# Moving half a projection slab beside the index scores, and splitting a threshold count between VectorE and ScalarE

**Profile.** How to read it: one execution, slowest core, us unless ns; L and a number is a source line. 1 busy time by engine, 2 the same in 40 slices (tenths; PEclk the granted TensorE clock), 3 DMA queues, 4 the chain that set the end, 5 groups by cost and what they waited for, 6 DMA issues and landing times. The chain is left out here.

```text
span 2388.7 us, 27804 instructions
## 1 busy us (share of the span) xinstructions
PE 2155.4 (90%) x10421; PEld 1591.1 (67%) x10421; DVE 1259.9 (53%) x2238; ACT 694.4 (29%) x1248; POOL 400.1 (17%) x477
## 2 busy tenths in 40 slices
PE   4999989986997999999999996597999876899998
PEld 2854464476446888888888885573888773667876
DVE  3762694348573333223333226548999476863433
ACT  2222111021002232222232223346112243671325
POOL 0920011022000000000000001322882440200110
PEclk8999999988998999999999997699999898999999
DMA  6443110001313333235333232221111102003101
GB/s 256 168 134 114 35 71 1 0 1 71 97 53 114 97 96 95 84 96 154 95 96 99 81 96 90 72 57 36 44 49 48 36 1 79 1 2 124 71 0 71
DMA packets 186349, 178.30 MB, mean 75 GB/s; under 512 B 12855, under 2 KB 157559, under 8 KB 182923
## 3 DMA queue, kind: packets, MB, share of 16 engines
q1 hardware_dynamic: 180266, 168.08, 22.7%
q0 software_dynamic: 2304, 8.39, 0.9%
q10 hardware_dynamic: 3680, 0.54, 0.1%
HBM read 163.08 MB, written 12.60 MB: 74 GB/s over the span
## 5 line engine op out<-in xcount | busy, mean ns | idle before, releaser
L1653 DVE TENSOR_TENSOR ff_part<-ff_raw,ff_part 128x1024 fp32r<-128x1024 f32 (+2 forms) x152 | 165.0, 1085 | 459.8 <-ACT ff_part L1604 459.8
L1527 PE MATMUL ps<-h,ff_part 128*128 128x512 f32 x704 | 275.4, 391 | 4.3 <-DVE ff_part L1653 4.3
L1604 ACT ACTIVATE ff_part<-ff_raw 128x1024 fp32r<-128x1024 f32 (+2 forms) x152 | 144.1, 948 | 450.9 <-PE ps L1529 448.7
L1528 PE MATMUL ps<-h,ff_part 128*128 128x512 f32 x704 | 275.1, 391 | 0.0
L1529 PE MATMUL ps<-h,ff_part 128*128 128x512 f32 x704 | 275.0, 391 | 0.0
L1527 PE MATMUL ps<-pj_part,h 128*128 128x512 f32 (+1 forms) x448 | 178.3, 398 | 11.7 <-POOL pj_part L2098 8.4
L1528 PE MATMUL ps<-pj_part,h 128*128 128x512 f32 (+1 forms) x448 | 174.8, 390 | 0.0
L1529 PE MATMUL ps<-pj_part,h 128*128 128x512 f32 (+1 forms) x448 | 174.5, 390 | 0.0
L2159 DVE TENSOR_SCALAR_CACHE_REDUCE pj_junk<-NM,prm 128x384 uint8<-128x384 f32 (+1 forms) x186 | 163.7, 943 | 1.1
L1527 PEld LDWEIGHTS ps<-h,ff_part 128*128 128x128 f32 x704 | 132.9, 189 | 32.2 <-DVE ff_part L1653 4.7
L1528 PEld LDWEIGHTS ps<-h,ff_part 128*128 128x128 f32 x704 | 132.9, 189 | 27.6
(11 more groups left out here) (548 smaller groups left out, 3903.4 us busy)
## 6 DMA issues: line engine op xcount, KB each, us to landing
ff_raw<-in_w_ffn_in SPq DMA_DIRECT2D x88, 512.0 KB, 3.7
s_wm<-in_w_mod SPq DMA_DIRECT2D x16, 1024.0 KB, 4.8
pj_raw<-in_w_in SPq DMA_DIRECT2D x56, 256.0 KB, 2.6
ff_raw<-in_w_ffn_out SPq DMA_DIRECT2D x32, 384.0 KB, 3.0
ff_raw<-in_w_ffn_out SPq DMA_DIRECT2D x32, 320.0 KB, 2.8
mod_w<-in_w_mod SPq DMA_DIRECT2D x8, 1024.0 KB, 8.3
mod_x<-in_x SPq DMA_DIRECT2D x8, 512.0 KB, 8.2
w_out<-in_w_out SPq DMA_DIRECT2D x4, 1024.0 KB, 8.7
```

Source lines behind the costliest of these rows:

```text
L1527: nc.tensor.matmul(out, w[0], x[0], start=first, stop=False)
L1528: nc.tensor.matmul(out, w[0], x[1], start=False, stop=False)
L1604: nc.scalar.activation(part[s % 2][0][:, 0:n, :], raw[s][:, 0:n, :], ACT.Copy).then_inc(hi, 1)
L1653: v.tensor_tensor(part[s % 2][1][:, 0:n, :], raw[s][:, 0:n, :], part[s % 2][0][:, 0:n, :].bitcast(F32), ALU.subtract).then_inc(lo, 1)
```

**Timings so far.**

| quantity | value |
| --- | --- |
| time, median of 3 runs | 2393.32 us (2391.67 to 2397.67) |
| time of the profiled execution | 2390.54 us |
| its span | 2388.7 us |
| granted TensorE clock, mean | 0.951 of full speed |
| TensorE matmul busy (PE) | 2155.4 us, 90% of the span |
| VectorE busy (DVE) | 1259.9 us, 53% |
| ScalarE busy (ACT) | 694.4 us, 29% |
| GpSimd busy (POOL) | 400.1 us, 17% |
| all slab matmuls, lines 1527 to 1529 on pj_part | 1344 matmuls |
| counting, line 2159 on VectorE | 186 passes, 163.7 us |

**Computes.**

```python
proj = h @ w_in[i]
(r_q, r_k, r_v, r_g, d_q, d_c, d_pe, d_g, i_q, i_k, i_w) = jnp.split(proj, split_at, axis=-1)
r_q = rotary(r_q.reshape(B, S, RET_HEADS, RET_DK), positions, RET_THETA)
r_k = rotary(r_k.reshape(B, S, RET_HEADS, RET_DK), positions, RET_THETA)
...
rel = jax.nn.relu(jnp.einsum('bthd,bsd->bths', qi, k_idx) * idx_scale)
score = jnp.einsum('bth,bths->bts', wi, rel).astype(jnp.float32)
score = jnp.where(valid[None], score, -jnp.inf)
top_val, top_idx = lax.top_k(score, n_sel)          # n_sel = 256
...
logits = jnp.where(sel_ok[:, :, None, :], logits, -jnp.inf)
prob = jax.nn.softmax(logits, axis=-1).astype(c_kv.dtype)
```

**Modification.** Three things. The retention key slab is also cut into two halves, and the quota beside the scores goes up to 88 triples instead of 64, so 24 triples of the first key half are issued there as well; the other triples of the two key halves follow, then four slabs. In each counting pass the two longest blocks are only compared on VectorE, writing 0 or 1, and ScalarE adds them up in place with Copy and an accumulator; ScalarE's other work (splits and evacuations) is ordered between those sums by a plan with 0.68 us per triple and 4.9 us per bit. In attention the last step of each mask moves from VectorE to ScalarE, and the mask of block 4 is made before the first logits instead of within the loop.

```diff
-    before, lead = 2 * KT * NH, 26
+    lead, beside = 26, 88
-    quota = [lead + int((before - lead) * x / wide[-1]) for x in wide]
-    turned = next(n for n, q in enumerate(quota) if q >= KT * NH)
-    quota[turned] = KT * NH
+    quota = [lead + int((beside - lead) * x / wide[-1]) for x in wide]
+    turned = [next(n for n, q in enumerate(quota) if q >= half * KT * NH) for half in (1, 2)]
+    for half in range(2):
+        quota[turned[half]] = (half + 1) * KT * NH
+    TRIPLE, BIT = 0.68, 4.9
+
+    def begins(u):
+        return TRIPLE * ((u - KT) * NH if u < 5 * KT else 4 * KT * NH + (u - 5 * KT) * NT) - TRIPLE * beside
...
                 queries(quota[n - 1] if n else lead, quota[n])
+            queries(beside, 3 * KT * NH)
             pe.wait_ge(S["relr"], len(pieces))
-            pe.wait_ge(S["ev"], 2 * NT)
-            with pe.Fori(3, len(slabs) + 1) as j:
+            queries(3 * KT * NH, 4 * KT * NH)
+            with pe.Fori(5, NP) as j:
                 slab(j)
...
+            def slab_work(made, taken, until):
+                while True:
+                    more = made < NP * KT and begins(made) - 8.0 < until
+                    done = taken < NT * (len(slabs) - 2) and ends(taken) - 1.5 < until
+                    if not more and not done:
+                        return made, taken
+                    if more and (not done or begins(made) - 8.0 < ends(taken) - 1.5):
+                        split(made // KT, range(made % KT, made % KT + 1))
+                        made += 1
+                    else:
+                        take_one(taken)
+                        taken += 1
...
+            made, taken = slab_work(made, 0, 3.0)
+            for b in range(32):
+                for j in range(NB - 2, NB):
+                    x = junk[:, packed(j + 2)]
+                    act.wait_ge(S["cmp"], 2 * b + j - (NB - 2) + 1)
+                    nc.scalar.activation(x, x, ACT.Copy, accum_out=cnt[:, j:j + 1]).then_inc(S["counted"], 1)
+                made, taken = slab_work(made, taken, 3.0 + BIT * (b + 1))
+            slab_work(made, taken, 1.0e6)
...
-            def count(bound):
-                for j in range(NB):
+            def count(bound, b):
+                for j in range(NB - 2, NB):
+                    v.tensor_scalar(junk[:, packed(j + 2)], K.NM[:, packed(j + 2)], bound(j), None, ALU.is_ge).then_inc(S["cmp"], 1)
+                for j in range(NB - 2):
                     x = K.NM[:, packed(j + 2)]
                     last = v.tensor_scalar(junk[:, packed(j + 2)], x, bound(j), 0.0, ALU.is_ge, ALU.add, accum_out=cnt[:, j:j + 1])
                 link(last)
+                dve.wait_ge(S["counted"], 2 * (b + 1))
                 link(v.tensor_scalar(keep[:], cnt[:], TOPK - 0.5, None, ALU.is_ge))
...
-    late = [2 * AH * p // 9 for p in range(9)]
+    late = (3, 5, 7, 9, 11, 13)
...
+            def lower(i):
+                act.wait_ge(S["pick"], NT - i)
+                x = K.NM[:, packed(i)]
+                nc.scalar.activation(x, x, ACT.Copy, scale=-LOW, bias=LOW).then_inc(S["masked"], 1)
+
+            for i in (7, 6, 5, 4):
+                lower(i)
             expo(0)
...
-                    link(v.scalar_tensor_tensor(out=x, in0=x, scalar=at, in1=run[:, 0:n], op0=ALU.is_gt, op1=ALU.add))
-                    link(v.tensor_scalar(x, x, 1.0, -LOW, ALU.subtract, ALU.mult))
-
-            for i in (7, 6, 5):
+                    v.scalar_tensor_tensor(out=x, in0=x, scalar=at, in1=run[:, 0:n], op0=ALU.is_gt, op1=ALU.add).then_inc(S["pick"], 1)
+                    dve.wait_ge(S["pick"], NT - i)
+
+            for i in (7, 6, 5, 4):
```

More of the change, by code:

```diff
@@ L1898, in stage_project @@
     w_in = [K.sem(f"pj_win{s}") for s in range(NR)]
-    names = "prm hi lo um tm ev angr tab rope rms itr iev smm relr used key chain pchain".split()
+    names = "prm hi lo um tm ev angr tab rope rms itr iev smm relr used cmp counted chain pchain".split()
     S = {n: K.sem("pj_" + n) for n in names}
@@ L1904, in stage_project, with ends @@
     pieces = [(i, 4 * m + a, c, e) for i, c, e, m in groups for a in range(4)]
-    NH = NT // 2
-    before, lead = 2 * KT * NH, 26
+    NH, NP = NT // 2, len(slabs) + 2
+    lead, beside = 26, 88
     wide = np.cumsum([e - c for i, c, e, m in groups])
-    quota = [lead + int((before - lead) * x / wide[-1]) for x in wide]
-    turned = next(n for n, q in enumerate(quota) if q >= KT * NH)
-    quota[turned] = KT * NH
+    quota = [lead + int((beside - lead) * x / wide[-1]) for x in wide]
+    turned = [next(n for n, q in enumerate(quota) if q >= half * KT * NH) for half in (1, 2)]
+    for half in range(2):
+        quota[turned[half]] = (half + 1) * KT * NH
     ahead = [KT + q // NH + 2 for q in quota]
+    TRIPLE, BIT = 0.68, 4.9
+    def begins(u):
+        return TRIPLE * ((u - KT) * NH if u < 5 * KT else 4 * KT * NH + (u - 5 * KT) * NT) - TRIPLE * beside
+    def ends(q):
+        j, i = 2 + q // NT, q % NT
+        return begins((3 + i // NH + 1) * KT if j == 2 else (j + 3) * KT) - TRIPLE * (NH - i % NH if j == 2 else NT - i)
     def table(t, lo, n, heads):
@@ L1935, in _ @@
                 load(k, k, (C_LAT, M_IQ), (C_IDX, N_IDX))
-            for half in range(2):
+            for half in range(4):
                 for k in range(KT):
-                    load((1 + half) * KT + k, k, (0, HALF))
-            with sp.Fori(3, len(slabs)) as j:
+                    load((1 + half) * KT + k, k, (half // 2 * HALF, HALF))
+            with sp.Fori(5, NP - 1) as j:
                 for k in range(KT):
-                    load(j * KT + k, k, ((j - 2) * HALF, HALF))
+                    load(j * KT + k, k, ((j - 3) * HALF, HALF))
             for k in range(KT):
-                load(len(slabs) * KT + k, k, (C_GATE, HALF))
+                load((NP - 1) * KT + k, k, (C_GATE, HALF))
         @block.tensor
@@ L1953, in slab @@
                         if k == 0 and not first:
-                            pe.wait_ge(S["ev"], (j - 2) * NT + i + 1)
+                            pe.wait_ge(S["ev"], (j - 3) * NT + i + 1)
                         last = product(nc, K.bank[i][:, 0:cols], [x[:, k, i * P:(i + 1) * P] for x in K.h3], [w[:, 0:cols] for w in part[k % NR]],
@@ L1966, in queries @@
                         pe.wait_ge(S["lo"], KT + u + 1)
[L1967 to L1970, removed]
+                    if k == 0 and half < 3:
+                        pe.wait_ge(S["ev"], (NT + (half - 1) * NH if half else 0) + i + 1)
+                    at = (half % 2 * NH + i) * P
+                    last = product(nc, K.bank[i + (NH if half == 3 else 0)][:], [x[:, k, at:at + P] for x in K.h3], [w[:] for w in part[k % NR]], k == 0, k == KT - 1)
                     if i == NH - 1:
@@ L2029, in take_half, with take_first, take_one @@
                         act.wait_ge(S["um"], (half + 2) * KT)
[L2030 to L2034, removed]
+                    evacuate(1 + half // 2, half % 2 * NH + i, K.bank[i + (NH if half == 3 else 0)])
+            def take_first():
                 for i in range(NT):
                     if i < NT - 1:
-                        act.wait_ge(S["tm"], j * (NT - 1) + i + 1 - (j > 0))
+                        act.wait_ge(S["tm"], i + 1)
                     else:
-                        act.wait_ge(S["um"], (j + 1 + (j > 0)) * KT)
-                    evacuate(j, i, K.bank[i])
+                        act.wait_ge(S["um"], KT)
+                    evacuate(0, i, K.bank[i])
+            def take_one(q):
+                j, i = 2 + q // NT, q % NT
+                if j == 2:
+                    half = 2 + i // NH
+                    if i % NH < NH - 1:
+                        act.wait_ge(S["tm"], NT - 1 + half * (NH - 1) + i % NH + 1)
+                    else:
+                        act.wait_ge(S["um"], (half + 2) * KT)
+                elif j == len(slabs) - 1:
+                    act.wait_ge(S["um"], NP * KT)
+                elif i < NT - 1:
+                    act.wait_ge(S["tm"], NT - 1 + 4 * (NH - 1) + (j - 3) * (NT - 1) + i + 1)
+                else:
+                    act.wait_ge(S["um"], (j + 3) * KT)
+                evacuate(j, i, K.bank[i])
+            def slab_work(made, taken, until):
[7 more added lines that the diff above has]
+                        made += 1
+                    else:
+                        take_one(taken)
+                        taken += 1
             split(0, range(4))
@@ L2047, in _ @@
             split(1, range(3))
-            take(0)
+            take_first()
             split(1, range(3, lead // NH + 1))
@@ L2064, in _ @@
                     nc.scalar.activation(rel[m % 4][:, 0:e - c], K.bank[4 + m % 4][:, 0:e - c], ACT.Relu, scale=IDIM ** -0.5).then_inc(S["relr"], 1)
-                while made < min(ahead[n], 3 * KT + 3):
+                while made < ahead[n]:
                     split(made // KT, range(made % KT, made % KT + 1))
                     made += 1
[L2068 to L2072, removed]
```

(27 more changed lines are left out.)

**Forecast.** VectorE and the TensorE-ScalarE handshake were taken to bound the scores, TensorE what follows. Slabs -11 us, scores +4 us and attention -2 us sum to -9 us: predicted 2384 us, range 2369 to 2400 us.

**Outcome.** The kernel now needs 0.75% more time.

The changed kernel takes 2412.2 us (median of four, 2408.43 to 2413.79) where the kernel before takes 2392.7 us: ratio 1.0075, 95% interval 1.0056 to 1.0094. It is slower by 0.75%. Its profiled execution took 2413.79 us with a span of 2411.8 us, 23.1 us longer than the span before.

The account below looks back on a forecast made before the run.

Parts of the forecast that it names:

- 24 triples moved beside the index scores cost 4 us there and save 16 us behind them: Index scores and slabs: 24 triples about fill 17.5 us of TensorE waiting; scores charged 4 us, slabs relieved of 16 us.
- A bit falls by about 1 us, to 4.9 us, or 5.4 us beside GpSimd: VectorE's counts: compares without sums shorten each bit from 5.9 us, or 6.4 us while GpSimd rotates, by about 1 us.
- The price of a compare without a sum, 0.75 us: VectorE's counts: a compare at 1024 columns was priced at 0.75 us, where the counting one took 1.21 us.
- the 6.4 us that the prediction read from the number of instructions in a window: VectorE's counts before the change: a bit while GpSimd rotates, from 35 to 38 instructions per 15 us, 15 a bit.
- The plan holds TensorE back by some 8 us: Slabs: with bits of about 5.3 us against ScalarE's planned 4.9 us, TensorE loses some 8 us, leaving 11 us saved.
- ScalarE's sums fit behind VectorE's other counts: Counts: sums of about 1.2 us each fit behind VectorE's four other counts, except at slab ends where eight evacuations queue.
- Attention gains 2 us: Attention: mask 4 fits VectorE's 10.97 us idle before the first logit; ScalarE steps delay first Exp about 1 us; gain 2 us.
- The strongest other way: Counts and slabs: ScalarE delays sums, bits take 6 us, slab splits drag; near 2402 us; slower overall was given 0.22.

**Why the prediction was wrong.**

The prediction was 2384 us, faster; measured were 2412.2 us, slower (ratio 1.0075, 1.0056 to 1.0094).

The main cause: ScalarE's new order ties the splitting of weights to VectorE's bits by a fixed plan of 4.9 us a bit, and the bits last 6.2 us in the mean and about 7 us beside GpSimd's rotations, so TensorE starves. It waits 32 us for split weights and evacuated banks while ScalarE stands idle for 97 us before compares that are not done. With only the plan's 4.9 us set to 6.3 us the kernel took 2386.09 us, 25 us less. With the counts put back on VectorE alone, without a plan by bits, and all else of the change kept, it took 2370.2 us, ratio 0.9907; so the split of the counts with its plan costs some 40 us, and the rest of the change gains some 22 us.

- **24 triples moved beside the index scores cost 4 us there and save 16 us behind them.** Right in the mechanism and nearly in size: the scores grew by 5.4 us (6.8 us with the counts back on VectorE), and with the counts back on VectorE the slabs ended 199.2 us after the counts began, 216.8 us before.
- **A bit falls by about 1 us, to 4.9 us, or 5.4 us beside GpSimd.** This is the step that failed. The price of a compare without a sum, 0.75 us, came from a row in attention beside which no GpSimd operation ran. Beside the rotations the two compares took 2.38 us instead of 1.35 us, six-column operations 0.66 us and at times 1.24 us instead of 0.17 us, and a bit mostly 6.94 us (7.07 us in the mean of eight). That is longer than before: there twelve bits beside the rotations took 6.77 us each, and not the 6.4 us that the prediction read from the number of instructions in a window. With the rotations left out the compares took 0.78 and 0.72 us and a bit 5.17 us, and the kernel took 2381.79 us. Even undisturbed a bit gained 0.77 us and not 1 us (5.94 us before, 5.17 us after), and it stayed 0.27 us over the plan.
- **The collision runs both ways.** That VectorE slows GpSimd the prediction did not have at all. Two of GpSimd's rotation lines grew from 0.74 to 1.09 and 1.05 us, so that a weight tile cost GpSimd 6.4 us instead of 5.7 us, where TensorE needs 5.3 us (24 matmuls at 15 us per 68). (The 5.7 us of before are above 5.3 us too, 7 us over 16 tiles, and TensorE stayed at 67 or 68 matmuls per window; that GpSimd's lead covered them is likely but not shown.) With a plan of 6.3 us a bit TensorE still ran at GpSimd's 6.4 us beside the rotations. With the compares in the counting form as well the kernel took 2378.81 us, and GpSimd's lines were back at 0.74 us.
- **The plan holds TensorE back by some 8 us.** The mechanism was seen, its size was too small by a factor of three or more: 25 us came back when only the plan's 4.9 us was set to 6.3 us, and the split of the counts costs some 40 us in all. About 3 us of it is an estimate for TensorE's granted clock, which was 0.50 and 0.51 behind its two longest waits (6.4 and 6.9 us) and 1.00 over the stage with the counts back on VectorE.
- **ScalarE's sums fit behind VectorE's other counts.** Right with the plan of 4.9 us: VectorE waited 0.3 us for them in all. With the plan of 6.3 us a bit they came late at three slab ends, 20.4 us in all.
- **Attention gains 2 us.** The mechanism was right: mask 4 fitted into VectorE's idle time, and the first Exp came 0.7 us later behind the first logit (2.2 instead of 1.45 us). Its size was too small: from the first logit to the first transpose behind attention the kernel took 135.4 us instead of 141.2 us, a gain of 5.8 us (8.4 us with the counts back on VectorE).
- **The strongest other way, a bit of 6 us because ScalarE delays the sums, near 2402 us.** Its effect came, with 6.2 us a bit and 2412.2 us; its cause did not. ScalarE's sums waited 97 us for VectorE's compares, and VectorE waited 0.3 us for the sums.

The Trainium skill, page "SBUF — State Buffer", section "Who interferes with whom", states that a VectorE instruction in a 2-port mode and a GpSimd instruction exclude each other for the whole instruction, and that tensor_scalar can run in such a mode, but not in the form that also writes out its accumulator. The trace agrees with that rule: compares without a sum and the GpSimd lines beside them stretch each other (1.35 to 2.38 us, 0.74 to about 1.1 us), and the counting form leaves GpSimd at 0.74 us.

**What to carry to other kernels.**

Price an instruction from a row where the same neighbours run: a form that is faster alone can be the one that collides with another engine, and the rows of before that already varied (here VectorE's six-column operations, 0.17 or 0.66 us) show it. Do not let an in-order engine that feeds the bottleneck wait for an engine that is not the bottleneck; if its order must be fixed by planned times, the plan has to hold for the slow neighbours too, and work for the bottleneck goes first. A helper engine that already runs near its limit (GpSimd, 14.4 of 15 us busy) can turn a stretch of its operations into time of the whole kernel: with the plan of 6.3 us a bit a weight tile took GpSimd 6.4 us instead of 5.7 us, and TensorE ran at 6.4 us a tile.

**What the runs showed of the hardware that was not expected.**

- VectorE's compare without a sum and GpSimd's two-input operation hold each other up (1.35 to 2.38 us for a pair of compares, 0.74 to 1.12 us for a GpSimd operation), while VectorE's counting form is untouched: 1.275 us at 1024 columns both in the kernel before and in the changed kernel with its compares in the counting form.
- The counting form costs VectorE 0.49 us more at 1024 columns (1.275 against 0.781 us without GpSimd beside it), yet beside a busy GpSimd it did not make the kernel longer: 2378.81 us against 2386.09 us, both with the plan of 6.3 us a bit (ratios 0.9921 to 0.996 and 0.9957 to 0.9987).
- Operations on six columns are hit as well: 0.17 us alone, 0.65 to 1.24 us beside GpSimd, and two of them, at 1736 and 1737 us, end within 0.03 us of the end of a GpSimd operation, as if they waited for it to finish. The three of a bit took 1.31 us in the mean in the changed kernel and 0.96 us before, a loss of 0.35 us a bit, against the 0.49 us that one compare without a sum gains undisturbed.
